# Rotary position step of the query and key heads: 32-partition shuffle on VectorE in place of a permutation matmul

## The diff under test

The permutation products leave TensorE, along with their matrix. VectorE handles two heads at a time in four operations of 32 x 576, one behind each of the four low splits of a step: a stream shuffle within 32 partitions that swaps the two halves, a product with cosine, a product with sine, and the sum. Each pair still runs two steps behind its projection. `rope_done` counts pairs instead of heads.

```diff
-            def rope_turn(head):
-                if head == 0:
-                    pe.wait_ge(masks_in, 16)
-                else:
-                    pe.wait_ge(rope_step, 2 * head - 1)
-                pe.wait_ge(qkv_evac, head // 2 + 1)
-                pe.matmul(vb[:, 0, 0:T], masks[0:ROT, M_PERM:M_PERM + P], qkvT[0:ROT, head, :], start=True, stop=True) \
-                    .then_inc(rope_perm, 1)
...
             def scores(p):
                 if p < 2:
-                    pe.wait_ge(rope_done, 2 * H + 1)
+                    pe.wait_ge(rope_done, H + 1)
...
             for j in range(2, CT + 12):
-                project(pe, Q_GLU + j, j % 2, 2 * j, after=rope_beside(j - CT) if j < CT + 11 else scores)
+                project(pe, Q_GLU + j, j % 2, 2 * j, after=scores if j == CT + 11 else None)
...
-            def rope(head):
-                row, r = qkvT[0:ROT, head, :], r_t[:, head % 2, :]
-                if head == 0:
-                    dve.wait_ge(masks_in, 16)
-                dve.wait_ge(rope_perm, head + 1)
-                dve.wait_ge(rope_done, max(head, 1))
-                dve.tensor_tensor(r, vb[0:ROT, 0, 0:T], sin, ALU.mult).then_inc(rope_step, 1)
-                dve.tensor_tensor(row, row, cos, ALU.mult).then_inc(rope_step, 1)
-                dve.wait_ge(rope_step, 2 * head + 2)
-                dve.tensor_tensor(row, row, r, ALU.add).then_inc(rope_done, 1)
+            half_turned = [(i + ROT // 2) % ROT for i in range(ROT)]
+            def rope(i, step):
+                pair, r = qkvT[0:ROT, 2 * i:2 * i + 2, :], r_t[:, :, :]
+                if step == 0:
+                    if i == 0:
+                        dve.wait_ge(masks_in, 16)
+                    dve.wait_ge(qkv_evac, i + 1)
+                    dve.wait_ge(rope_done, i + 1)
+                    dve.stream_shuffle(r, pair, half_turned).then_inc(rope_perm, 1)
+                elif step == 1:
+                    dve.wait_ge(rope_perm, i + 1)
+                    dve.tensor_tensor(pair, pair, over(cos, 2), ALU.mult).then_inc(rope_step, 1)
+                elif step == 2:
+                    dve.tensor_tensor(r, r, over(sin, 2), ALU.mult).then_inc(rope_step, 1)
+                else:
+                    dve.wait_ge(rope_step, 2 * i + 2)
+                    dve.tensor_tensor(pair, pair, r, ALU.add).then_inc(rope_done, 1)
...
                 for s in range(4):
                     split_lo(dve, Q_QKV + 1 + j, s)
-                    if s % 2 and 0 <= j - 2 < H:
-                        rope(2 * (j - 2) + s // 2)
+                    if 0 <= j - 2 < H:
+                        rope(j - 2, s)
```

More of the change, by code:

```diff
@@ L165 @@
 K_N = K_HEAD + 2 * H - 1
-M_P, M_S, M_RC, M_RS, M_PERM = 0, 384, 672, 960, 1248
-M_N = M_PERM + P
+M_P, M_S, M_RC, M_RS, M_N = 0, 384, 672, 960, 1248
 def layer_kernel(nc, xT_d, cT_d, glu0_d, w_ada_d, w_in_d, w_out_d, w_q_d, keys_d, u_d, v_d, u_rows, v_rows, ck_d, cv_d,
@@ L731, in _ @@
             pool.memset(zq[:, :, :], 0.0).then_inc(zero_ready, 1)
-            pool.wait_ge(rope_done, 2 * H + 1)
+            pool.wait_ge(rope_done, H + 1)
             pool.dma_start(k_out, qkvT[:, H:2 * H, :]).then_inc(k_out_done, 16)
@@ L1361, in _ @@
             turn_row(ADA_FIRST - 1, 1)
-            def rope_turn(head):
-                if head == 0:
-                    pe.wait_ge(masks_in, 16)
-                else:
-                    pe.wait_ge(rope_step, 2 * head - 1)
-                pe.wait_ge(qkv_evac, head // 2 + 1)
-                pe.matmul(vb[:, 0, 0:T], masks[0:ROT, M_PERM:M_PERM + P], qkvT[0:ROT, head, :], start=True, stop=True) \
-                    .then_inc(rope_perm, 1)
-            def rope_beside(j):
-                def after(s):
-                    if s % 2 and 0 <= j - 2 < H:
-                        rope_turn(2 * (j - 2) + s // 2)
-                return after
             for quarter in range(2, 4):
@@ L2620 @@
     masks[ROT // 2:ROT, M_RS:M_RS + T] = np.sin(ang)
-    masks[np.arange(ROT), M_PERM + (np.arange(ROT) + ROT // 2) % ROT] = 1.0
     ins = {
```

## What the kernel has to compute

```python
def _rope(x, pos):
    inv = ROPE_THETA ** (-jnp.arange(0, ROT_DIM, 2) / ROT_DIM)      # ROT_DIM = 32
    ang = pos[:, None] * inv[None, :]
    cos, sin = jnp.cos(ang)[None, :, None, :], jnp.sin(ang)[None, :, None, :]
    x1, x2 = x[..., :ROT_DIM // 2], x[..., ROT_DIM // 2:ROT_DIM]
    rot = jnp.concatenate([x1 * cos - x2 * sin, x2 * cos + x1 * sin], axis=-1)
    return jnp.concatenate([rot, x[..., ROT_DIM:]], axis=-1)

z = h @ w_in
a, gt, q, k, v = jnp.split(z, [...], axis=-1)
... _rope(heads(q), pos), _rope(heads(k), pos), heads(v)
```

## Baseline

| what | before |
|---|---|
| time, median of 3 runs | 2203.46 us |
| profiled execution, span | 2202.3 us |
| TensorE matmul busy | 2137.6 us (97%) |
| VectorE busy | 1653.2 us (75%) |
| ScalarE busy | 912.7 us (41%) |
| GpSimd busy | 384.3 us (17%) |
| share of TensorE in the chain that ended last | 89% |

### Its profile

The page is one execution under the profiler, slowest core; times in us unless marked ns, Lnnn a source line. Parts: engine busy times, 40 slices in busy tenths (PEclk is TensorE's granted clock), DMA queues, the critical chain, the costliest instruction groups (busy, mean ns, idle before and its releaser), DMA issues.

```text
span 2202.3 us, 37014 instructions
## 1 busy us (share of the span) xinstructions
PE 2137.6 (97%) x14950; PEld 1891.5 (86%) x14950; DVE 1653.2 (75%) x2620; ACT 912.7 (41%) x1091; POOL 384.3 (17%) x341
## 2 busy tenths in 40 slices
PE   7899999899999999999999999999999999999996
PEld 1499888778889999999998998898899899899996
DVE  3269777744457799888888888888888887876686
ACT  1332323453353228544444444344444444444444
POOL 1044001200000018111212222221222221211000
PEclk9999999999999999999999999999999999999998
DMA  9957666688854446688899899999999999988753
GB/s 399 417 225 296 262 262 256 255 330 323 344 221 141 154 165 257 244 325 319 323 369 370 347 382 362 357 362 366 379 359 363 373 358 355 373 333 298 282 208 120
DMA packets 113330, 673.47 MB, mean 306 GB/s; under 512 B 12336, under 2 KB 13744, under 8 KB 50320
## 3 DMA queue, kind: packets, MB, share of 16 engines
q1 hardware_dynamic: 77184, 444.63, 52.7%
q0 software_dynamic: 33648, 219.49, 25.9%
q10 hardware_dynamic: 2336, 7.05, 0.8%
HBM read 649.17 MB, written 21.95 MB: 305 GB/s over the span
## 4 chain that ended last, share of the span: by engine, by line
PE 89%; DMA 5%; DVE 4%; ACT 1%; issue 1%; SPq 0%; POOL 0%; DVEq 0%; ACTq 0%
PE vb L1757 18%; PE vb L1742 15%; PE vb L1759 7%; PE vb L1744 7%; PE zb L570 6%; PE zb L572 5%; PE zb L571 5%; PE vb L1794 4%; PE zb L1684 3%; DMA ada_first<-in_w_ada 3%; PE vb L1708 2%; PE vb L1327 2%; PE zb L1782 2%; PE vb L1756 1%; PE vb L1574 1%; DVE lo L510 1%
## 5 line engine op out<-in xcount | busy, mean ns | idle before, releaser
L505 ACT ACTIVATE hi<-raw_two 128x1024 fp32r<-128x1024 f32 x624 | 655.5, 1058 | 916.8 <-PE vb L1757 213.1
L510 DVE TENSOR_TENSOR lo<-raw_two,hi 128x1024 fp32r<-128x1024 f32 x624 | 765.2, 1232 | 340.5 <-ACT hi L505 335.7
L1742 PE MATMUL vb<-act_hl,hi 128*128 128x416 f32 x1728 | 524.1, 369 | 0.0
L1757 PE MATMUL vb<-w_rest,hi 128*128 128x416 f32 x1440 | 464.8, 367 | 0.0
L1744 PE MATMUL vb<-act_hl,lo 128*128 128x208 f32 x1620 | 419.6, 259 | 0.0
L1742 PEld LDWEIGHTS vb<-act_hl,hi 128*128 128x128 f32 x1728 | 318.4, 188 | 36.0 <-issue 28.2
L1759 PE MATMUL vb<-w_rest,lo 128*128 128x208 f32 x1200 | 310.1, 258 | 0.0
L1744 PEld LDWEIGHTS vb<-act_hl,lo 128*128 128x128 f32 x1620 | 309.0, 191 | 0.2
L570 PE MATMUL zb<-act_hl,hi 128*128 128x288 f32 x960 | 287.8, 300 | 0.4 <-DVEq L2035 0.4
L571 PE MATMUL zb<-act_hl,hi 128*128 128x288 f32 x960 | 282.6, 294 | 0.0
L572 PE MATMUL zb<-act_hl,lo 128*128 128x288 f32 x960 | 282.2, 294 | 0.0
(11 more groups left out here) (314 smaller groups left out, 2753.3 us busy)
## 6 DMA issues: line engine op xcount, KB each, us to landing
raw_two<-in_v SPq DMA_DIRECT2D x128, 1024.0 KB, 7.6
raw_two<-in_u SPq DMA_DIRECT2D x112, 1024.0 KB, 7.2
raw_two<-in_w_in SPq DMA_DIRECT2D x40, 1024.0 KB, 9.5
ada_first<-in_w_ada SPq DMA_DIRECT2D x64, 512.0 KB, 8.7
ada_mid<-in_w_ada SPq DMA_DIRECT2D x64, 512.0 KB, 5.2
ada_late<-in_w_ada SPq DMA_DIRECT2D x64, 512.0 KB, 7.4
raw_two<-in_w_out SPq DMA_DIRECT2D x16, 1024.0 KB, 6.4
raw_two<-in_w_q SPq DMA_DIRECT2D x16, 1024.0 KB, 4.8
```

Source lines behind the costliest of these rows:

```text
L505: act.activation(hi[s][:, :], raw[4 * (q % 2) + s], ACT.Copy).then_inc(hi_ready, 1)
L510: dve.tensor_tensor(lo[4 * (q % 2) + s][:, :], raw[4 * (q % 2) + s], hi[s][:, :].bitcast(F32), ALU.subtract) \
L1742: last = pe.matmul(out[:, 0:2 * ND], w_h, act_hl[:, k, :, 0:ND], start=(k == 0), stop=(k == KC - 1))
L1757: last = pe.matmul(out[:, 0:2 * ND], v_h, w[:, e % 2, :, :], start=(e == 0), stop=(e == GI - 1))
```

## Measured

Faster: a run takes 0.6% less time than it did.

The changed kernel takes 2190.78 us (median of 4 runs, 2188.54 to 2191.86) against 2204.27 us before (now the median of 4 runs): 13.5 us less, a ratio of 0.994 with a 95% interval of 0.9929 to 0.9952. The profiled execution has a span of 2186.7 us and is the quickest of the four.

The account below looks back on a forecast made before the run. TensorE was taken to bound the attention projection; 12.3 us of products and about 1 us of waits go, about 1 us may be lost to later weight loads, so likeliest 2191 us, range 2186 to 2200.

Parts of the forecast that it names:

- TensorE bounds the stage and the products lie on its path, 12.3 us in all: Attention projection: TensorE is busy throughout; removing 16 permutation products from its order saves 8 x 0.86 + 8 x 0.68 = 12.3 us.
- About 1 us of waits for VectorE goes too: Attention projection: TensorE's waits for the rotation on VectorE disappear as well, estimated at about 1 us.
- VectorE takes 3 us more and doesn't take the bound: Rotation on VectorE: 24 us in place of 21, fitting the 2 us of 15 idle in its fuller stretches.
- The fixed part of about 0.13 us: VectorE's rotation: fixed cost within 0.44 us for 288 elements, giving an estimated 0.75 us per double-length operation.
- About 1 us may be lost to later weight loads: Behind the attention projection: everything moves ahead almost whole, but later weight loads may take back about 1 us.
- The way to the other side: Attention projection: slow shuffle delays low splits, TensorE waits about 2 us in eight steps, near 2208 us; slower overall had 0.05.

## Looking back

### Why the prediction was right, and which sizes were off

The main cause: the 16 permutation products stood in the order of TensorE, which is busy almost without a gap in this stage (119.54 of 120 us before), and they cost 12.8 us there. With 16 unused products of the same shape put back, the rotation staying on VectorE, the kernel took 2202.82 us, a ratio of 1.0002 (0.9992 to 1.0012) to the kernel before, against 0.994 without them.

- *TensorE bounds the stage and the products lie on its path, 12.3 us in all.* The mechanism held; the term was 0.5 us low. The forecast took 0.86 us for a product ahead of a unit and 0.68 ahead of adaLN products. With the products put back, 7.26 us pass from one product to the next; half a step without one takes 6.35 us (48 matmuls at 0.132 us), so the first kind costs 0.91 us. The second costs 0.68. The mean is 0.80, which is also what two steps show: 33.56 us with four products, 30.37 without. Part of the difference is a reading: the forecast took 0.15 us as the usual length of a matmul in the chain, from a listing of its longest pieces alone, where the stream takes 0.13.
- *About 1 us of waits for VectorE goes too.* TensorE's first score product started 13.70 us earlier after the change, 12.8 of which are the products, so 0.9 us; the trace of before lists waits of TensorE's weight loads for the rotation of 1.3 and 0.2 us, and of its matmuls of 0.7. It was shown in traces, not in medians.
- *VectorE takes 3 us more and doesn't take the bound.* Both held: 0.80 us for the shuffle and 0.74 for a product of 576 elements, 24 us in place of 21. The fixed part of about 0.13 us that the forecast took off a double-length operation is borne out: twice the 0.44 us of 288 elements less 0.74 leaves 0.14. A rotation head by head, which raised VectorE's busy time in 120 us of the stage from 105.60 to 107.33, left the time at 2188.54 us. The room is not wide: with 24 us more, VectorE was busy for all of the stage and the kernel took 2196.48 us, 5.7 more; in the profiled execution about 1.5 us went to a lower clock behind a wait of TensorE.
- *About 1 us may be lost to later weight loads.* This was over-sized: 13.70 us at the first scores were still 13.45 us at 630 us.
- *The way to the other side, a shuffle several times slower than a product, which holds up the low splits and through them TensorE.* It was 1.08 times as slow. That work added on VectorE reaches TensorE in this way is borne out in kind: with the 24 us of spare products, TensorE's matmuls waited for low splits three times, 4.2 us in all. How much a slow shuffle would have cost was not measured.

The gain adds up in the traces: 12.8 us of products and 0.9 of waits, less 0.25 lost on the way, are 13.45 us, and the medians show 13.5. The forecast gain was 12.3 us, so that the time itself came within 0.3 us of the forecast is partly luck: the median of before had moved up by 0.8 us, from 2203.46 to 2204.27, with its fourth run.

Why a product of 288 columns cost 0.80 us where the stream takes a matmul of 288 columns every 0.13 us was no step of the forecast; two runs take it apart. Put back as one rounded product of 128 rows, a product cost 0.15 us. With 32 rows, 0.44: ahead of a unit the stream halts at the change of shape, with starts 0.22, 0.32 and 0.24 us apart in place of 0.13. The Trainium skill (TensorEngine Tiling (Array Packing), "Key Properties") says that changing the tiling mode drains TensorE; the trace agrees as far as these starts show it. In fp32, as two instructions, a product cost 0.80. So 0.15 us are columns, 0.29 the 32-row shape in a stream of 128-row ones, 0.36 the fp32 form, each a mean over the places ahead of a unit and ahead of adaLN products.

### What to carry to other kernels

Where one engine is busy without a gap, a small instruction there costs its whole place in the order, and that is read from the start-to-start times in the chain, not from its busy time: here 0.80 us for a product whose two instructions read 0.45 us each and overlap. Work that moves to the engine beside it is free only as long as that engine has room over a whole step, so add up its busy time per step first. A small product that has to stay in a stream of 128-row rounded products is far cheaper in their shape and form: 0.15 us against 0.80. That is a price of TensorE's time alone: the cheap products here went unused, and rounding the operands has to be allowed for.

### What the runs showed of the hardware

- A 32-row product in a stream of 128-row products costs 0.29 us more than a 128-row one of the same 288 columns and type (0.44 against 0.15 us, both means over four places in two steps).
- The fp32 form costs 0.36 us more than the rounded one at 288 columns and 32 rows (0.80 against 0.44 us); it shows as two matmul instructions in place of one.
- A stream shuffle within 32 partitions takes 800 ns for 576 fp32 elements and 470 ns for 288, beside 740 and 440 ns for a product of two tensors.
- Behind a wait of 2.2 us TensorE's granted clock fell: 14 matmuls of 288 columns started 0.24 us apart in place of 0.13. Behind a wait of 1.9 us it fell in the profiled execution of before (128 small products in 5.37 us) and in none of the others (3.70 us).
